# Column halves for the weighted sums, and the last rows of three projections done half by half

### What is the reference?

```
xn = RMSNorm(x); h = xn @ w_in            # GLA q/k/v/gates, DSA q/k/v, indexer, merge gates
A  = per_head_rmsnorm(GLA(h)) * silu(g_r)  # 4 heads, dk 128, dv 256: S_t = diag(a_t) S + k_t^T v_t
B  = sparse attention: softmax(q k^T over the chosen keys) @ v      # 8 query heads, 2 kv heads, hd 64
y  = (sig(g_a) * (A @ Wa) + sig(g_b) * (B @ Wb)) @ w_out ;  x += RMSNorm(y)
u  = RMSNorm(x) @ w_up (2 x 2816); causal conv of width 3; gelu(u1) * u2 @ w_down ;  x += RMSNorm(.)
```

### What does the change do?

- Weighted sums: one matmul per key block and kv group now gives only the 64 output rows of its group (columns `64 g` to `64 g + 63` of `v_rows`), the two groups alternate, and their banks change from 6 and 7 to 1 and 2. All eight heads are turned before the last two rows of gv (four ahead of each) and copied ahead of the highs of wb.
- The branch projection wa, out and down take their last four rows with all products of the left half of the columns first, then those of the right half. The first quarter of the merge is turned ahead of the last row of wa's right half; wb comes before the turning of the gated heads. The fillers (`warm`) at the merge go, those ahead of x1t shrink from 6 to 2.
- ScalarE makes the highs of ga one by one between the prefix sums instead of six ahead of them; VectorE takes the low of a prefix sum before that of a ga row; some highs and lows of wa and out change place.
- At both norms ScalarE squares the right half as soon as it is filled, and VectorE multiplies the left half by the gain first, then the right.

```diff
--- before.py
+++ after.py
@@ -48,7 +48,8 @@
 KT = SEQ // P
 ENDS = (HALO + DEC, N)
 WARM_UP = 12
-KEEP_WARM = {"mgt0": 4, "x1t0": 6}
+KEEP_WARM = {"x1t0": 2}
+LATE_ROWS = 4
 GROUPS = KF // 2
 Y_PARTS = (slice(0, D // 2), slice(D // 2, 3 * D // 4), slice(3 * D // 4, D))
 BIG, TAKEN = 1.0e30, -3.4e38
@@ -106,7 +107,7 @@
          ("l2", 0, 1), ("l6", 3, 1), ("l3", 6, 1), ("l7", 7, 1), ("mt4", 4, 2), ("mt5", 5, 2), ("mt6", 4, 2), ("mt7", 5, 2),
          ("sc", 6, 1), ("kot", 7, 1), ("ga0", 1, 1), ("ga1", 2, 1), ("gb0", 4, 1), ("gb1", 5, 1), ("gv0", 0, 1), ("gv1", 3, 1), ("s0", 6, 1), ("s1", 7, 1),
          ("pt0", 1, 1), ("pt4", 2, 1), ("pt1", 4, 1), ("pt5", 5, 1), ("pt2", 1, 1), ("pt6", 2, 1), ("pt3", 4, 1), ("pt7", 5, 1),
-         ("pv0", 6, 2), ("o0", 0, 2), ("o1", 3, 2), ("pv1", 7, 2), ("gt0", 1, 2), ("gt1", 2, 2),
+         ("pv0", 1, 2), ("o0", 0, 2), ("o1", 3, 2), ("pv1", 2, 2), ("gt0", 1, 2), ("gt1", 2, 2),
          ("wb0", 4, 1), ("wb1", 5, 1), ("wa0", 1, 2), ("wa1", 2, 2),
          ("mgt0", 0, 2), ("mgt1", 3, 2), ("mgt2", 6, 2), ("mgt3", 7, 2), ("out0", 4, 1), ("out1", 5, 2), ("e0", 6, 1), ("e1", 7, 1),
          ("x1t0", 2, 1), ("x1t1", 3, 1), ("x1t2", 0, 1), ("x1t3", 1, 1), ("x1_root", 0, 1)]
@@ -512,13 +513,10 @@
                 nc.scalar.activation(lg[0:N, i, :], lg[0:N, i, :], ACT.Exp, scale=-1.0, bias=neg_max[:, i:i + 1],
                                      accum_out=row_sum[:, i:i + 1]).then_inc(sem("exp_ready"), 1)
 
-            hi("ga", 0, HI_SLOTS)
-            for f in range(4):
+            for f in range(KD):
                 x_sums(f)
                 exps(f)
-            for f in range(4, KD):
-                x_sums(f)
-                exps(f)
+                hi("ga", min(f, HI_SLOTS), min(f + 1, HI_SLOTS))
             filled(act, "kot")
             nc.scalar.activation(k_left_rows[:, :], ps[0:N, BANK["kot"], :], ACT.Copy).then_inc(emptied("kot"), 1)
             act.wait_ge(sem("av_ready"), 1)
@@ -542,16 +540,15 @@
                 nc.scalar.activation(dsa_hi[r, :, :], ps[r, BANK[f"pv{g}"], :].rearrange("p (b t) -> p b t", b=4), ACT.Copy)\
                     .then_inc(emptied(f"pv{g}"), 1)
 
-            for n in HEAD_ORDER[:4]:
+            for n in HEAD_ORDER:
                 turned(n)
             hi("wb", 0, 4)
             logs_and_exps()
             for q in range(2):
                 filled(act, f"gv{q}")
                 nc.scalar.activation(v_own[:, 512 * q:512 * q + 512], ps[0:N, BANK[f"gv{q}"], :], ACT.Copy).then_inc(emptied(f"gv{q}"), 1)
-            for n in HEAD_ORDER[4:]:
-                turned(n)
-            attended(0)
+            for g in range(KVH):
+                attended(g)
 
             for q in range(2):
                 filled(act, f"o{q}")
@@ -563,11 +560,11 @@
                 c = slice(2 * q, 2 * q + 2)
                 link(nc.scalar.activation(head_root[:, c], head_sq[:, c], ACT.Ln, bias=sm("eps")))
                 nc.scalar.activation(head_root[:, c], head_root[:, c], ACT.Exp, scale=-0.5).then_inc(sem("head_root"), 1)
-            attended(1)
+            hi("wa", 0, 2)
             for q in range(2):
                 filled(act, f"gt{q}")
                 nc.scalar.activation(gla_hi[:, 4 * q:4 * q + 4, :], blocks(f"gt{q}"), ACT.Copy).then_inc(emptied(f"gt{q}"), 1)
-            hi("wa", 0, KD)
+            hi("wa", 2, KD)
             hi("out", 0, 4)
             for q in range(4):
                 filled(act, f"mgt{q}")
@@ -581,9 +578,9 @@
             nc.scalar.activation(squares[:, 0:512], bank("out0"), ACT.Square, scale=D ** -0.5, accum_out=mix_ms[:, 0:1]).then_inc(emptied("out0"), 1)
             emptied_by(act, "out0", 1)
             half_mean(mix_ms, "four_eps")
+            filled(act, "out1")
+            nc.scalar.activation(squares[:, 512:D], bank("out1"), ACT.Square, scale=D ** -0.5, accum_out=mix_ms[:, 1:2]).then_inc(emptied("out1"), 1)
             emptied_by(act, "out1", 1)
-            nc.scalar.activation(squares[:, 512:D], bank("out1"), ACT.Square, scale=D ** -0.5, accum_out=mix_ms[:, 1:2]).then_inc(emptied("out1"), 1)
-            emptied_by(act, "out1", 2)
             token_root(mix_ms, sem("mix_root"))
             for q in range(2):
                 filled(act, f"x1t{2 * q}")
@@ -634,9 +631,9 @@
             nc.scalar.activation(squares[:, 0:512], bank("down0"), ACT.Square, scale=D ** -0.5, accum_out=f_ms[:, 0:1]).then_inc(emptied("down0"), 1)
             emptied_by(act, "down0", 1)
             half_mean(f_ms, "eps")
+            filled(act, "down1")
+            nc.scalar.activation(squares[:, 512:D], bank("down1"), ACT.Square, scale=D ** -0.5, accum_out=f_ms[:, 1:2]).then_inc(emptied("down1"), 1)
             emptied_by(act, "down1", 1)
-            nc.scalar.activation(squares[:, 512:D], bank("down1"), ACT.Square, scale=D ** -0.5, accum_out=f_ms[:, 1:2]).then_inc(emptied("down1"), 1)
-            emptied_by(act, "down1", 2)
             token_root(f_ms, sem("f_root"))
 
         @block.vector
@@ -814,12 +811,12 @@
                                                op0=ALU.mult, op1=ALU.subtract).then_inc(emptied(f"mt{f}"), 1)
 
             for f in range(4):
+                x_sums_lo(f)
                 lo("ga", f, f + 1)
-                x_sums_lo(f)
             logits(1)
             for f in range(4, KD):
-                lo("ga", f, min(f + 1, HI_SLOTS))
                 x_sums_lo(f)
+                lo("ga", min(f, HI_SLOTS), min(f + 1, HI_SLOTS))
             emptied_by(dve, "gr1", 2)
             emptied_by(dve, "gr0", 2)
             nc.vector.scalar_tensor_tensor(out=silu[:, :, :], in0=silu[:, :, :], scalar=0.5,
@@ -853,7 +850,8 @@
                 tt(dsa_lo[r, :, :], ps[r, BANK[f"pv{g}"], :].rearrange("p (b t) -> p b t", b=4), dsa_hi[r, :, :].bitcast(F32), ALU.subtract)\
                     .then_inc(emptied(f"pv{g}"), 1)
 
-            attended_lo(0)
+            for g in range(KVH):
+                attended_lo(g)
 
             dve.wait_ge(sem("silu_ready"), 1)
             for q in range(2):
@@ -863,12 +861,12 @@
                     ins = nc.vector.scalar_tensor_tensor(out=gla[:, h, :], in0=ps[:, BANK[f"o{q}"], DV * (h % 2):DV * (h % 2) + DV],
                                                          scalar=head_root[:, h:h + 1], in1=silu[:, h, :], op0=ALU.mult, op1=ALU.mult)
                 ins.then_inc(emptied(f"o{q}"), 1)
-            attended_lo(1)
+            lo("wa", 0, 2)
             for q in range(2):
                 emptied_by(dve, f"gt{q}", 1)
                 tt(gla_lo[:, 4 * q:4 * q + 4, :], blocks(f"gt{q}"), gla_hi[:, 4 * q:4 * q + 4, :].bitcast(F32), ALU.subtract)\
                     .then_inc(emptied(f"gt{q}"), 1)
-            lo("wa", 0, 4)
+            lo("wa", 2, 4)
 
             for name in ("ga", "gb"):
                 for q in range(2):
@@ -879,7 +877,7 @@
                 nc.vector.scalar_tensor_tensor(out=mg[:, halves[q]], in0=tg[:, 1, halves[q]], scalar=1.0, in1=bank(f"wb{q}"),
                                                op0=ALU.add, op1=ALU.mult).then_inc(emptied(f"wb{q}"), 1)
             lo("wa", 4, KD)
-            lo("out", 0, 3)
+            lo("out", 0, 2)
 
             quarters = [slice(D // 4 * q, D // 4 * q + D // 4) for q in range(4)]
 
@@ -904,6 +902,8 @@
                 merge(q)
                 if q in (1, 2):
                     merged_lo(q - 1)
+                if q == 1:
+                    lo("out", 2, 3)
             merged_lo(2)
             lo("out", 3, 5)
             merged_lo(3)
@@ -911,10 +911,11 @@
 
             def times_gain(out, name, gain, root):
 
-                filled(dve, f"{name}1")
-                tt(out[:, halves[1]], bank(f"{name}1"), gain[:, halves[1]], ALU.mult).then_inc(emptied(f"{name}1"), 1)
                 emptied_by(dve, f"{name}0", 1)
                 link(tt(out[:, halves[0]], bank(f"{name}0"), gain[:, halves[0]], ALU.mult))
+                emptied_by(dve, f"{name}1", 1)
+                tt(out[:, halves[1]], bank(f"{name}1"), gain[:, halves[1]], ALU.mult).then_inc(emptied(f"{name}1"), 1)
+                emptied_by(dve, f"{name}1", 2)
                 dve.wait_ge(sem(root), 1)
 
 
@@ -1054,12 +1055,12 @@
                     ins = pe.matmul(bank(fill), w, xg_hi[:, k, frames], start=False, stop=(k == KD - 1))
                 close_bank(fill, ins)
 
-            def split(name, x_hi, x_lo, wait=lambda k: None):
+            def split(name, x_hi, x_lo, wait=lambda k: None, late=0, in_late=lambda k: None):
 
                 rows = dict(SECTIONS)[name]
                 for q in range(2):
                     open_bank(f"{name}{q}")
-                for k in range(rows):
+                for k in range(rows - late):
                     r = ROW0[name] + k
                     slot, c = row_slot(r)
                     wait(k)
@@ -1077,6 +1078,27 @@
                     if k < rows - 1:
                         ins.then_inc(sem("row_used"), 1)
 
+                for q in range(2 if late else 0):
```

(97 more changed lines are left out.)

### Where does the old version spend its time?

How to read it: one execution, slowest core, us unless ns; L and a number is a source line. 1 busy time by engine, 2 the same in 40 slices (tenths; PEclk the granted TensorE clock), 3 DMA queues, 4 the chain that set the end, 5 groups by cost and what they waited for, 6 DMA issues and landing times.

```text
span 349.4 us, 4839 instructions; the slowest of 8 cores (341.1 to 349.4 us)
## 1 busy us (share of the span) xinstructions
PE 329.2 (94%) x1866; PEld 270.6 (77%) x1866; DVE 239.1 (68%) x415; ACT 173.7 (50%) x288; POOL 15.8 (5%) x44
## 2 busy tenths in 40 slices
PE   5899999999998999999989996999999999999992
PEld 5738687799555688579966784789999999997881
DVE  1298999999918967676163956745645565589983
ACT  2189403705439462675474754463333423568942
POOL 1030000000000000000010000000001000030000
PEclk9698998799999999999999996999999999999997
DMA  6999803059995008996475597778999999999901
GB/s 172 308 346 328 318 14 113 2 164 272 311 294 163 0 0 278 316 344 221 166 226 196 176 279 267 251 229 234 336 318 335 339 338 356 349 290 312 340 23 60
DMA packets 14167, 81.97 MB, mean 235 GB/s; under 512 B 1616, under 2 KB 2912, under 8 KB 5312
## 3 DMA queue, kind: packets, MB, share of 16 engines
q1 hardware_dynamic: 12512, 75.20, 66.4%
q0 software_dynamic: 1488, 6.45, 5.4%
q10 hardware_dynamic: 144, 0.01, 0.0%
HBM read 79.86 MB, written 1.79 MB: 234 GB/s over the span
## 4 chain that ended last, share of the span: by engine, by line
PE 75%; DMA 12%; DVE 5%; ACT 5%; issue 1%; SPq 1%; DVEq 0%; ACTq 0%
PE ps L1034 27%; DMA slot<-weights 8%; PE ps L1074 6%; PE ps L1069 6%; PE ps L1070 5%; DMA xg<-x_keys_t 5%; PE ps L1048 4%; PE ps L1050 4%; PE ps L1087 3%; PE ps L1054 3%; PE ps L1250 3%; PE ps L1256 2%; ACT row_hi L411 2%; PE ps L1272 2%; DVE slot_lo L652 2%; PE ps L1188 1%
## 5 line engine op out<-in xcount | busy, mean ns | idle before, releaser
L652 DVE TENSOR_TENSOR slot_lo<-slot,row_hi 128x1024 fp32r<-128x1024 f32 x72 | 84.7, 1221 | 22.5 <-ACT row_hi L411 22.4
L411 ACT ACTIVATE row_hi<-slot 128x1024 fp32r<-128x1024 f32 x72 | 72.0, 1055 | 23.4 <-DMA slot<-weights 21.9
L1034 PE MATMUL ps<-x1t,slot 128*128 128x128 f32 x704 | 79.0, 275 | 0.0
L1034 PEld LDWEIGHTS ps<-x1t,slot 128*128 128x128 f32 x704 | 78.8, 192 | 0.1
L621 ACT ACTIVATE hc<-hbuf,small_sb 128x128 f32<-128x128 f32 x44 | 18.1, 482 | 22.9 <-DVE hbuf L966 22.9
L1048 PE MATMUL ps<-xg_hi,row_hi 128*128 128x512 f32 x48 | 21.7, 453 | 0.0
L976 DVE SCALAR_TENSOR_TENSOR hc<-hbuf,small_sb,hc 128x128 f32<-128x128 f32 x44 | 12.5, 347 | 12.8 <-ACT hc L621 12.8
L1050 PE MATMUL ps<-xg_lo,row_hi 128*128 128x512 f32 x48 | 21.0, 437 | 0.0
L1034 PEld LDWEIGHTS ps<-xn,slot 128*128 128x128 f32 x160 | 18.4, 194 | 0.1
L1034 PE MATMUL ps<-xn,slot 128*128 128x128 f32 x160 | 18.4, 276 | 0.0
L1069 PE MATMUL ps<-row_hi,u_hi 128*128 128x512 f32 x44 | 17.2, 392 | 0.0
(11 more groups left out here) (243 smaller groups left out, 575.6 us busy)
## 6 DMA issues: line engine op xcount, KB each, us to landing
slot<-weights SPq DMA_DIRECT2D x68, 1024.0 KB, 8.8
xg<-x_keys_t SPq DMA_DIRECT2D x4, 512.0 KB, 14.8
x_rows_sb<-x_rows POOLq DMA_DIRECT2D x1, 1536.0 KB, 20.4
gains_sb<-gains POOLq DMA_DIRECT2D x2, 512.0 KB, 10.8
cache_sb<-cache POOLq DMA_DIRECT2D x1, 768.0 KB, 12.8
small_sb<-small SPq DMA_DIRECT2D x1, 730.5 KB, 16.3
xg<-x_own_t SPq DMA_DIRECT2D x2, 256.0 KB, 4.5
s_in<-state POOLq DMA_DIRECT2D x1, 512.0 KB, 6.7
```

What stands on the lines that cost most here:

```text
L411: nc.scalar.activation(row_hi[:, r % HI_SLOTS, :], panels[slot][:, c], ACT.Copy).then_inc(sem("hi_made"), 1)
L652: return nc.vector.tensor_tensor(out, a, b, op)
L1034: ins = pe.matmul(ps[:, BANK[name], w * c:w * c + w], unit(un), x(i), start=(i == 0), stop=(i == k - 1))
```

### What were the times without the change?

| | before |
|---|---|
| time, median of 2 runs | 349.11 us (348.72 to 349.50) |
| the profiled execution | 351.28 us, span of its slowest core (core 7) 349.4 us |
| spans of the 8 cores | 341.1 to 349.4 us |
| TensorE busy | 329.2 us, 94% |
| VectorE, ScalarE busy | 239.1 us (68%), 173.7 us (50%) |
| DMA | 81.97 MB, mean 235 GB/s |
| longest line group on the chain | TensorE in `project`, 27% of the span (up) |

### Faster or slower?

Run time went down by 1.6%.

With the change the kernel took 344.73 us (median of 11 runs, 343.09 at best) beside 349.57 us for the kernel before in the same session: a ratio of 0.9841, with a 95% interval of 0.9814 to 0.9869, which is 5.6 us less. The median takes in executions in which one die ran at a lower clock; the ratio leaves them out.

A forecast was written before the change was run, and what follows sets the result against it. Where the change acts, TensorE was taken to bound the kernel. The terms summed as 349.1 - 12.3 - 2.0 + 4.3 = 339.1 us; with a little kept back, the forecast was 339.5 us, range 335 to 346.

The forecast's parts named there:

- the place of wb: Ahead of wa: turning the gated heads right ahead of their use exposes their copies, a cost of about 1.0 us.
- Halves of the array: Weighted sums: if column halves overlap, the sixteen instructions take about 4.0 us, which saves 3.3 us.
- The wait for the probabilities: Ahead of the weighted sums: all turns lie ahead of the last value row, so TensorE's 1.31 us wait for copies goes.
- The prefix sums: In the prefix sums: TensorE loses its 1.33 us wait for VectorE.
- The merge: After wa: the 2.73 us wait behind out's lows on VectorE goes, 0.5 us left; 1.05 us of filler disappears.
- The clock: Stretch around the merge: granted clock 0.66 with 6.96 us busy; kept up, it gives 2.6 us back.
- The late rows: Last four rows of the projections: later transfers cost 1.0 us in the branch, 1.5 in out, 0.3 in down.
- The two norms: Tails of both norms: one square of 0.70 us and one short step leave each, about 1 us twice.

### Why the prediction had the right sign and too large a size

I had forecast 339.5 us (335 to 346), 9.6 us less. Measured were 344.7, and by the ratio 5.6 us less: inside the range near its upper end, and a bit over half of the gain. It is 1.6% less; I had given 0.72 to more than 2% and 0.25 to this. A weight row is split in a high part, which ScalarE makes, and a low part, which VectorE makes behind it. The gap at the merge is the time from the last product of the branch projection wa to the first of the out projection. Stage times are means of the 8 cores in one profiled execution of each kernel.

**The main cause.** The gain comes from the attention part of the change: the weighted sums in column halves, all heads turned ahead of the last value rows, and the branch projection wb placed ahead of the turning of the gated heads. With that part alone the kernel had a ratio of 0.986 (0.975 to 0.997) to the kernel before, with all the rest alone (late rows, fillers, norms, order of the other highs and lows) 0.998 (0.994 to 1.001), with both 0.984. From the first logit to the last product of down the mean core took 236.4 us before, 232.9 with the attention part alone, 236.2 with the rest alone and 232.8 with both. Of the 3.6 us of the attention part, 1.8 lie ahead of the branch projection wa (45.27 to 43.45 us from the first value product to wa's first). Another 2.2 lie behind it, between wa and the turning of x behind the first norm (31.08 to 28.85); 0.5 us were lost again in earlier stages that the part doesn't touch.

**The step that failed: the place of wb counted as a cost.** I had put it down as 1.0 us for copies of the gated heads that it exposes, and as no gain. It is worth at least as much as the column halves. The projection wb now runs before the gated heads are turned, so it frees its weight slots earlier, and the pause for the heads falls while the next panels arrive. Before, three pairs of highs waited about 2 us each for transfers on core 7, and the last pair's lows stood ahead of the merge. The gap was set by the landing of one transfer: on each core its time after wa's first product less 5.0 to 5.2 us. With wb first, the two transfers ahead of that one are issued 2.7 us earlier against wa, it takes 5.7 us instead of 7.8 and lands 7.4 us after wa's first product instead of 9.3, and seven highs and seven lows run without a pause; the gap is 2.8 to 2.9 us on every core. With the heads turned first again and all else of the attention part kept, wa came 0.9 us later and the way from wa to the turning of x took 0.8 us more, the gap followed the transfer's landing again on all cores (2.5 to 4.3 us), and the ratio was 0.997 (0.992 to 1.002). That is 1.7 us for the place of wb. The 1.4 us behind wa that stayed gained in that run are a gap shorter by 0.7 us, because the same transfer took 7.1 us instead of 7.8, and a clock that fell on one core and not on four (0.7 us); why the transfer took less is open.

**Halves of the array: right, but not passed on.** I took 3.3 us for the overlap of the weighted sums in two column halves; measured were 3.4 (the sixteen instructions took 7.03 us with whole columns and 3.65 with halves). I missed that the outputs that come next need `s_mid`, which VectorE makes behind four lows of wb, however early TensorE is: a new wait of 1.80 us on every core. With the change but whole columns, the way from the first value product to wa was only 1.26 us longer. Of this overlap the Trainium skill says, on its page "TensorE: Matmul & The Clock Gate" in "Part 3: Packing small matmuls — row/col tiling", that small outputs placed on different columns of the array run at once, 2.38 times as fast for three tiles. Two fp32 halves here gave 7.03 / 3.65 = 1.93 times, which agrees that they overlap.

**The wait for the probabilities: right.** I had counted TensorE's wait of 1.31 us for the copied heads as gained. The first weighted sum started 3.05 us after the last value product before and follows at once now; the values take 1.76 us more, as the last turns moved into them, so 1.3 us remain.

**The prefix sums: wrong.** I had counted TensorE's 1.33 us wait for VectorE in them as gained. From the first logit to the scores behind the prefix sums the mean core took 22.90 us before and 22.84 after. Core 7, which I had read, gained 0.4 us; six of the eight cores had waited only 0.8 to 1.0 us. After the change two waits for the same lows, 0.7 us together on every core, stand in place of the one.

**The merge: the wait went, its cause was another.** I had put 2.73 us of wait and 1.05 us of filler down to the order of VectorE's lows. The gap from wa to out did fall from 4.20 to 0.65 us. But 1.4 us of it fall with the attention part alone, with those lows in their old place and the filler kept: the lows themselves had waited for a transfer. With the late rows and the moved low of out kept but the attention part undone, the gap fell as well (0.64 us) and wa and out grew by 2.35 and 1.96 us: a wait moved, not taken away.

**The clock: sized on the slowest core.** I took 2.6 us back, from a stretch of core 7 at a granted clock of 0.66. On cores 6 and 7 the out projection had taken 14.2 and 14.1 us, on cores 4 and 1 13.4 and 13.0, and on cores 0, 2, 3 and 5 11.8, as their clock had never fallen there; the mean is 12.7. With the attention part alone it took 11.8 on all eight. So the term was 2.3 to 2.4 us for two cores and is 0.9 us for the mean.

**The late rows: the costs were underestimated.** For the last four rows done half by half I took 1.0 us in wa, 1.5 in out and 0.3 in down, and 1.0 for the gated heads. Measured were 1.3 in wa (12.39 for 11.06), 2.0 in out (13.85, and 11.83 with out row by row), nothing in down (31.19 and 31.18), and 1.62 of wait for the heads. With wa alone put back row by row, the way from wa to the turning of x took 0.8 us more; with out alone put back, 1.1 us less.

**The two norms: two thirds of the size.** I took 1 us each; measured were 0.67 (3.09 to 2.42) and 0.66 us (6.39 to 5.73), as the product with the gain, no longer done beforehand, now lies on the path. The second is less sure: four other kernels with the same last norm took 5.77 to 6.07. The first hangs on the late rows: with out row by row the way from its end to the turning of x took 3.17 us, no less than before the change.

**The slowest core.** The first logit starts 101 to 104 us into the span before and 99 to 104 after, by waits at the start that the change doesn't touch. The time is the worst of eight such draws. In the profiled execution core 7 gained 10.5 us, of which 3.2 lie ahead of the first changed stage, and core 0, which started the logits at 103.6 us, took its place. My sum was one for core 7. By stages the mean core gained 4.3 us (3.7 up to down's last product, 0.7 behind it). The slowest core can gain more, since before the change the way from wa to the turning of x differed from core to core (29.1 to 33.4 us) and now hardly does (28.9 to 29.8); that this makes up the 5.6 us was not worked out.

### What carries over to other kernels?

Where weights stream through a ring of slots, the order of the stages decides when slots come free: place a stage that only consumes weights ahead of a pause, not behind it, and look at what stands behind a late low or high before blaming the order on the engine that makes it. A stage that is made shorter on TensorE is worth what the next wait leaves of it, so read when the next stage's other inputs are ready. Where the time is that of the slowest of several cores, read a gap or a fallen clock on all cores before it goes into the sum.

### What did the hardware show that was not expected?

- The clock did not follow the length of the gap alone, nor that of the longest wait in it. Before the change it fell in out on core 4 after 3.3 us from wa to out, with TensorE idle for at most 1.09 us at a time, and stayed up on cores 2, 3 and 5 after 4.2 to 4.4 us with up to 2.13 us of idle time. With the heads turned ahead of wb, much the same pause (6.6 to 6.7 us from the first output to wb's first product) left six cores at full clock and brought cores 0 and 1 down; core 0 shows 0.63 in the window of wb:

```profile
190.00:194.00 4.00, 4.00 (x13) 3.15 (x13) 2.85 (x5) 2.14 (x4) 0.00 (x0) 0.63 0.18 29
```

- The same transfer of 1 MB, issued at the same moment of the stage, took 6.7 to 8.6 us on the eight cores before the change, and 4.8 to 6.1 us with wb first, when the two transfers ahead of it had been issued 2.7 us earlier.
- The up stage took 80.03 us from the turning of x1 to down on each core of each of the eight kernels, though the DMA engines were 99% busy in it before the change (330 GB/s on core 7, from 240 to 312 us). All that the change won or lost was won or lost before it and behind it.
